# Overflow tokens taken from the regular loop, and the end stage of a hybrid encoder layer regrouped around prefetched rows and diagonal matrices

## The edit

In the overflow turns, VectorE takes the group already turned by the loop's last pass, and gathers and turns the next one afterwards. The end stage's rows (`fP`, `fS`, `gfin_b`, all of `xf`) lie over `gu_odd` and are loaded by ScalarE's queue once the last regular gate-up product is done; ScalarE also makes fifteen diagonal matrices of gates. Each tile has its own buffer `yg`, so GpSimd issues all twenty gathers at once, in the order sample tile, then tiles 0 to 3. TensorE sums three of the four rows through the diagonal matrices into PSUM; VectorE adds the fourth.

```diff
--- before.py
+++ after.py
@@ -174,8 +174,8 @@
             dn_t = experts.enter_context(nc.sbuf_tensor("down_w", [P, DNC * SLOT], F32))
             gu1_t = experts.enter_context(nc.sbuf_tensor("gu_odd", [P, GUC * SLOT], F32))
             ex_t = experts.enter_context(nc.sbuf_tensor("expert_work", [P, EX_WORDS], F32))
-        NF = 3
-        FIN_WORDS = (6 * NF + 8) * D
+        EARLY_AT = (GUC + DNC) * SLOT
+        FIN_WORDS = EARLY_AT + GUC * SLOT
         with nc.sbuf_tensor("final_work", [P, FIN_WORDS], F32) as fin_t:
             pass
         psum = ctx.enter_context(nc.psum_tensor("psum", [P, 8, 512], F32))
@@ -324,13 +324,13 @@
         brow, bias_b = ex.take(3 * QW), ex.take(3 * QW)
 
         fi = Carver(fin_t, FIN_WORDS)
-        yg = [fi.take(4 * D) for _ in range(NF)]
-        xf = [fi.take(D) for _ in range(NF)]
-        fo = [fi.take(D) for _ in range(NF)]
-        facc = fi.take(D)
+        yg = [fi.take(TOPE * D) for _ in range(T)]
+        fi.take(EARLY_AT - fi.at)
+        xf = [fi.take(D) for _ in range(T)]
         fP = [fi.take(D) for _ in range(3)]
         fS = [fi.take(D) for _ in range(3)]
         gfin_b = fi.take(D)
+        gate_diag = fi.take(T * (TOPE - 1) * P).rearrange("p (t k n) -> p t k n", t=T, k=TOPE - 1)
 
 
         sm = Carver(small, 300)
@@ -388,10 +388,11 @@
         ys_ready, ys_stored = sem("ys_ready"), [sem("ys_stored0"), sem("ys_stored1")]
         gu_added, experts_done = sem("gu_added"), sem("experts_done")
         fin_rows = sem("fin_rows")
-        fin_x = [sem(f"fin_x{n}") for n in range(NF)]
-        fin_y = [sem(f"fin_y{n}") for n in range(NF)]
+        fin_y = [sem(f"fin_y{t}") for t in range(T)]
+        diag_made, f_sum = sem("diag_made"), sem("f_sum")
         f_made, f_sq, f_var, f_sqrt, f_out = (sem(n) for n in ("f_made", "f_sq", "f_var", "f_sqrt", "f_out"))
-        f_stored = [sem(f"f_stored{n}") for n in range(NF)]
+        f_stored = sem("f_stored")
+        FIN_DMAS = 7 + T
         idx_copied = sem("idx_copied")
         pool_settled = sem("pool_settled")
         turn_settled = sem("turn_settled")
@@ -581,26 +582,12 @@
                         next_bias(j + NE, e_next)
 
 
-            sp.wait_ge(experts_done, 1)
-            for n, m in enumerate((5, 6, 7)):
-                sp.dma_start(fP[n], mod_dram[0:1, m * D:(m + 1) * D].to_broadcast([P, D])).then_inc(fin_rows, 16)
-                sp.dma_start(fS[n][0:DEC, :], mod_dram[1:2, m * D:(m + 1) * D].to_broadcast([DEC, D])).then_inc(fin_rows, 16)
-            sp.dma_start(gfin_b, a["g_final"].unsqueeze(0).to_broadcast([P, D])).then_inc(fin_rows, 16)
-
-            def load_x2(t):
-                sp.dma_start(xf[t % NF][0:ROWS[t], :], x2_dram[TOK[t]:TOK[t] + ROWS[t], :]).then_inc(fin_x[t % NF], 16)
-
-            for t in range(NF):
-                load_x2(t)
-            for t in range(T):
+            for n, t in enumerate(ORDER):
                 R = ROWS[t]
-                sp.wait_ge(f_out, t + 1)
+                sp.wait_ge(f_out, n + 1)
                 dst = y_sample[0] if t == SAMPLE else y_prompt[0, TOK[t]:TOK[t] + P, :]
-                sp.dma_start(dst, fo[t % NF][0:R, :]).then_inc(f_stored[t % NF], 16)
-                if t + NF < T:
-                    load_x2(t + NF)
-            for n in range(NF):
-                sp.wait_ge(f_stored[n], 16 * len(range(n, T, NF)))
+                sp.dma_start(dst, yg[t][0:R, 0:D]).then_inc(f_stored, 16)
+            sp.wait_ge(f_stored, 16 * T)
 
 
         @block.scalar
@@ -813,6 +800,18 @@
             with act_e.Fori(0, NE) as b:
                 for g_ in range(GB):
                     gate_sigmoid(b * GB + g_, g_)
+            act_e.wait_ge(gu_done, NE * GUC)
+            for n, m in enumerate((5, 6, 7)):
+                act_e.dma_start(fP[n], mod_dram[0:1, m * D:(m + 1) * D].to_broadcast([P, D])).then_inc(fin_rows, 16)
+                act_e.dma_start(fS[n][0:DEC, :], mod_dram[1:2, m * D:(m + 1) * D].to_broadcast([DEC, D])).then_inc(fin_rows, 16)
+            act_e.dma_start(gfin_b, a["g_final"].unsqueeze(0).to_broadcast([P, D])).then_inc(fin_rows, 16)
+            for t in ORDER:
+                act_e.dma_start(xf[t][0:ROWS[t], :], x2_dram[TOK[t]:TOK[t] + ROWS[t], :]).then_inc(fin_rows, 16)
+            for t in ORDER:
+                for k in range(1, TOPE):
+                    c = TOPE * t + k
+                    ins = sc.activation(gate_diag[:, t, k - 1, :], ident, ACT.Copy, scale=gates[:, c:c + 1])
+                ins.then_inc(diag_made, 1)
             in_sbuf(act_e, ("over",))
             n_over = act_e.value_load(over[0:1, NOV:NOV + 1], min_val=0, max_val=NOV)
             with act_e.If(n_over > 0):
@@ -826,11 +825,11 @@
             act_e.wait_ge(bias_ready, n_over + NE + 1)
             act_e.wait_ge(dn_done, (n_over + NE) * DNC)
             note(act_e, experts_done)
-            for t in range(T):
+            for n, t in enumerate(ORDER):
                 R = ROWS[t]
-                act_e.wait_ge(f_made, t + 1)
-                sc.activation(facc[0:R, :], xf[t % NF][0:R, :], ACT.Square, accum_out=ss[0:R, t:t + 1]).then_inc(f_sq, 1)
-                act_e.wait_ge(f_var, t + 1)
+                act_e.wait_ge(f_made, n + 1)
+                sc.activation(yg[t][0:R, D:2 * D], xf[t][0:R, :], ACT.Square, accum_out=ss[0:R, t:t + 1]).then_inc(f_sq, 1)
+                act_e.wait_ge(f_var, n + 1)
                 sc.activation(rr[0:R, t:t + 1], vv[0:R, t:t + 1], ACT.Sqrt).then_inc(f_sqrt, 1)
 
 
@@ -1246,55 +1245,51 @@
             n_over = dve.value_load(over[0:1, NOV:NOV + 1], min_val=0, max_val=NOV)
             with dve.If(n_over > 0):
                 with dve.Fori(0, n_over) as jj:
+                    dve.wait_ge(bias_ready, jj + NE + 1)
+                    dve.wait_ge(gu_done, (jj + NE + 1) * GUC)
+                    gated(jj + NE * GB, 0)
                     dve.wait_ge(gathered, jj * 16 + (GB * (NE + 1) + 1) * 16)
                     dve.sem_inc(turn_settled, 1)
                     v.transpose(xgT[0][:, 0], xg[:, 0:QW].rearrange("p (f k) -> p k f", k=KD)).then_inc(xgT_ready, 1)
-                    dve.wait_ge(bias_ready, jj + NE + 1)
-                    dve.wait_ge(gu_done, (jj + NE + 1) * GUC)
-                    gated(jj + NE * GB, 0)
                     dve.wait_ge(ys_stored[0], jj * 16 + (NE // 2 + 1) * (GB * 16))
                     dve.wait_ge(dn_done, (jj + NE + 1) * DNC)
                     rows_out(jj + NE * GB, 0, 0)
                     spread_bias(jj + NE + 1, jj + (NE * GB + 1))
 
 
-            dve.wait_ge(fin_rows, 16 * 7)
+            dve.wait_ge(fin_rows, 16 * FIN_DMAS)
             for x, rws in ((fP, P), (fS, DEC)):
                 order(v.scalar_tensor_tensor(out=x[2][0:rws, :], in0=x[2][0:rws, :], scalar=1.0, in1=gfin_b[0:rws, :],
                                              op0=ALU.add, op1=ALU.mult))
 
-            def combine(t):
+            def combine(n, t):
                 R = ROWS[t]
                 row = fS if t == SAMPLE else fP
-                x2, o, y = xf[t % NF][0:R, :], fo[t % NF][0:R, :], yg[t % NF]
-                dve.wait_ge(fin_y[t % NF], 64 * (t // NF + 1))
-                if t >= NF:
-                    dve.wait_ge(f_stored[t % NF], 16 * (t // NF))
-                order(v.tensor_scalar(o, y[0:R, 0:D], gates[0:R, 4 * t:4 * t + 1], None, ALU.mult))
-                for k in range(1, TOPE):
-                    order(v.scalar_tensor_tensor(out=o, in0=y[0:R, k * D:(k + 1) * D], scalar=gates[0:R, 4 * t + k:4 * t + k + 1],
-                                                 in1=o, op0=ALU.mult, op1=ALU.add))
+                x2, o = xf[t][0:R, :], yg[t][0:R, 0:D]
+                dve.wait_ge(f_sum, n + 1)
+                dve.wait_ge(fin_y[t], 16 * TOPE)
+                order(v.scalar_tensor_tensor(out=o, in0=o, scalar=gates[0:R, TOPE * t:TOPE * t + 1], in1=group(n)[0:R, :],
+                                             op0=ALU.mult, op1=ALU.add))
                 order(v.tensor_tensor(o, o, row[0][0:R, :], ALU.mult))
-                dve.wait_ge(fin_x[t % NF], 16 * (t // NF + 1))
                 v.tensor_tensor(x2, x2, o, ALU.add).then_inc(f_made, 1)
 
-            def last_norm(t):
+            def last_norm(n, t):
                 R = ROWS[t]
                 row = fS if t == SAMPLE else fP
-                x2, o = xf[t % NF][0:R, :], fo[t % NF][0:R, :]
-                dve.wait_ge(f_sq, t + 1)
+                x2, o = xf[t][0:R, :], yg[t][0:R, 0:D]
+                dve.wait_ge(f_sq, n + 1)
                 v.tensor_scalar(vv[0:R, t:t + 1], ss[0:R, t:t + 1], 1.0 / D, EPS, ALU.mult, ALU.add).then_inc(f_var, 1)
-                dve.wait_ge(f_sqrt, t + 1)
+                dve.wait_ge(f_sqrt, n + 1)
                 inv_sqrt(r3, rr, vv, slice(t, t + 1), R)
                 order(v.scalar_tensor_tensor(out=o, in0=x2, scalar=r3[0:R, t:t + 1], in1=row[2][0:R, :],
                                              op0=ALU.mult, op1=ALU.mult))
```

(39 more changed lines are left out.)

## The program it belongs to

```python
def expert_ffn(xb, w_gu, b_gu, w_dn, b_dn):
    gu = xb @ w_gu + b_gu
    gate = jnp.minimum(gu[..., :D_FF], SWIGLU_LIMIT)
    up = jnp.clip(gu[..., D_FF:], -SWIGLU_LIMIT, SWIGLU_LIMIT)
    glu = gate * jax.nn.sigmoid(gate * SWIGLU_ALPHA)
    return ((up + 1) * glu) @ w_dn + b_dn
...
    out = jax.ops.segment_sum(ys * slot_gate[:, None].astype(ys.dtype), slot_tok,
                              num_segments=n_tok + 1)[:n_tok]
...
    x = x + gt2 * moe_ffn(modulate(rms_norm(x, g_ffn), sh2, sc2), w_router, b_router, w_gu, b_gu, w_dn, b_dn)
...
def final_norm(x, c, w_mod_final, b_mod_final, g_final):
    shift, scale = adaln_params(c, w_mod_final, b_mod_final, 2)
    return modulate(rms_norm(x, g_final), shift, scale)
```

## Where the time went without the edit

| what | before |
|---|---|
| time, median of 3 runs | 1739.4 us (1730.57 to 1740.42) |
| time of the profiled execution | 1740.48 us |
| its span | 1738.8 us |
| TensorE busy | 1504.0 us (86%) |
| VectorE busy | 799.4 us (46%) |
| DMA, mean over the span | 304 GB/s |
| last regular down product's rows added, from | 1619.08 us |
| overflow turn's rows added, from | 1655.54 us |
| first end load issued, at | 1661.02 us |
| first VectorE work of the end stage, at | 1678.98 us |

### One profiled run, no edit

The page is one execution under the profiler, slowest core; times in us unless marked ns, Lnnn a source line. Parts: engine busy times, 40 slices in busy tenths (PEclk is TensorE's granted clock), DMA queues, the critical chain, the costliest instruction groups (busy, mean ns, idle before and its releaser), DMA issues.

```text
span 1738.8 us, 38016 instructions
## 1 busy us (share of the span) xinstructions
PE 1504.0 (86%) x15780; PEld 718.0 (41%) x15780; DVE 799.4 (46%) x1786; ACT 227.3 (13%) x545; POOL 276.2 (16%) x392
## 2 busy tenths in 40 slices
PE   2998889778997499999999999999999999999500
PEld 1664654555644334434344343343343333433200
DVE  1459997443335525334243343342442433533238
ACT  2141214534323000000000000000000000000001
POOL 1013202200020111211112112111121121121031
PEclk7798999655698599999999999999999999999755
DMA  9235547300085589999999999999999999997572
GB/s 348 76 120 203 194 146 245 77 1 7 1 298 206 210 347 417 419 418 421 417 420 420 418 420 419 418 421 418 418 421 419 419 420 419 419 419 285 229 272 96
DMA packets 88802, 528.70 MB, mean 304 GB/s; under 512 B 20523, under 2 KB 25789, under 8 KB 63405
## 3 DMA queue, kind: packets, MB, share of 16 engines
q1 hardware_dynamic: 57192, 471.23, 66.3%
q0 software_dynamic: 26320, 52.64, 9.3%
q10 hardware_dynamic: 5236, 4.12, 0.8%
HBM read 499.91 MB, written 27.89 MB: 304 GB/s over the span
## 4 chain that ended last, share of the span: by engine, by line
PE 63%; DMA 24%; DVE 7%; ACT 3%; issue 2%; ACTq 1%; POOL 0%; SPq 0%; POOLq 0%; DVEq 0%
PE psum L1694 22%; DMA down_w<-in_w_down 19%; PE psum L1701 18%; PE psum L1524 5%; PE psum L1662 3%; PE psum L1628 2%; PE psum L1532 2%; PE psum L1643 2%; DMA front_ring<-in_w_in 1%; DVE final_work L1275 1%; PE psum L1503 1%; PE psum L1636 1%; DMA raw_ring<-in_b_mod 1%; DMA final_work<-in_g_final 1%; DMA expert_work<-h_dram,keep 1%
## 5 line engine op out<-in xcount | busy, mean ns | idle before, releaser
L1694 PE MATMUL psum<-gu_even,expert_work 128*32 128x512 f32 x3136 | 344.0, 598 | 25.6 <-DVE expert_work L1251 16.7
L1701 PE MATMUL psum<-down_w,expert_work 128*32 128x256 f32 x6208 | 347.9, 382 | 16.6 <-DMA down_w<-in_w_down 12.4
L1694 PE MATMUL psum<-gu_odd,expert_work 128*32 128x512 f32 x3072 | 332.6, 592 | 0.0
L1192 DVE TENSOR_TENSOR expert_work<-psum,expert_work 128x512 f32<-128x512 f32 x97 | 64.4, 664 | 507.0 <-PE psum L1694 507.0
L1701 PEld LDWEIGHTS psum<-down_w,expert_work 128*32 128x32 f32 x6208 | 201.1, 110 | 177.5 <-issue 37.1
L1694 PEld LDWEIGHTS psum<-gu_even,expert_work 128*32 128x32 f32 x3136 | 103.6, 111 | 255.8 <-issue 253.3
L1438 POOL DMA_DIRECT2D ys_dram<-expert_work x97 | 70.3, 725 | 832.8 <-DVE expert_work L1207 823.9
L1694 PEld LDWEIGHTS psum<-gu_odd,expert_work 128*32 128x32 f32 x3072 | 101.3, 110 | 221.5 <-issue 218.8
L809 ACT ACTIVATE expert_work<-expert_work 128x256 f32<-128x256 f32 x97 | 40.5, 418 | 1012.6 <-DVE expert_work L1194 1012.6
L1524 PE MATMUL psum<-front_ring,work 128*128 128x512 f32 (+2 forms) x320 | 117.0, 527 | 0.0
L1432 POOL DMA_INDIRECT expert_work<-h_dram,keep x100 | 98.6, 986 | 49.6 <-POOL keep L1428 26.5
(11 more groups left out here) (309 smaller groups left out, 1212.6 us busy)
## 6 DMA issues: line engine op xcount, KB each, us to landing
gu_even<-in_w_gate_up SPq DMA_DIRECT2D x68, 2048.0 KB, 21.8
down_w<-in_w_down SPq DMA_DIRECT2D x66, 2048.0 KB, 18.8
gu_odd<-in_w_gate_up SPq DMA_DIRECT2D x64, 2048.0 KB, 22.8
front_ring<-in_w_mod SPq DMA_DIRECT2D x12, 2048.0 KB
ys_dram<-expert_work POOLq DMA_DIRECT2D x97, 128.0 KB, 14.8
front_ring<-in_w_in SPq DMA_DIRECT2D x4, 2048.0 KB
front_ring<-in_w_mod_final SPq DMA_DIRECT2D x4, 2048.0 KB
front_ring<-in_w_out SPq DMA_DIRECT2D x2, 2048.0 KB
```

The source lines that it names most:

```text
L1192: v.tensor_tensor(gu_s[g_], psum[:, g_, :], bias_b[:, 0:2 * QW], ALU.add).then_inc(gu_added, 1)
L1694: last = mm(psum[GT * u:GT * u + GT, g_, :], lhsT=xT[:, g_, k, :], rhs=w[:, :, u * QW:(u + 1) * QW], start=(k == 0), stop=(k == KD - 1))
L1701: last = mm(down_sum(g_)[GT * u:GT * u + GT, :], lhsT=actT[g_][:, k, :], rhs=dn_slot(c)[:, k % 4, u * QW:(u + 1) * QW], start=(k == 0), st ...
```

## Forecast, written ahead of the run

Down weights were to bound the overflow turn, then VectorE the end stage: stage start 1651, first sum near 1665, five tiles 38 us, last store 2.3 us, giving 1705 us; range 1695 to 1718. The gathers' own path gave 1696.

## Measured

Change in run time: -1.5%.

The kernel with the change took 1709.99 us (median; 1708.69 to 1712.96) against 1738.61 us before (now the median of four runs): 28.6 us less. The ratio of the times, estimated over all runs and not from the two medians, is 0.9847 with a 95% interval of 0.9813 to 0.9881.

A forecast was written before the change was run, and what follows sets the result against it.

The forecast's parts named there:

- the turn: Overflow turn after the last regular expert: gate-up starts while down weights land; down product ends near 1646 instead of 1655.5, 9 to 10 us saved.
- the end stage: Last stretch, row gathers to last store: starts near 1651 instead of 1661, VectorE paces it, ends at 1705 us.
- The 15.05 us for the modulation rows: VectorE's wait for these rows at the end, 15.05 us, was to go entirely.
- the sample tile's six wide matmuls: TensorE at the end stage's start: about 0.6 to 0.85 us each at the low clock, from 64 narrow ones in 9.77 us.
- The first sum: End stage: after the sample's four gathers, 3 us of landing and six wide matmuls, the first sum comes near 1665.
- 7.6 predicted: VectorE in the end stage: about 7.6 us a tile instead of 10.9, so five tiles make 38 us.
- The other side: Overflow turn and end stage: prefetch starves the down weights, gathers run at half rate, both gains vanish, 1742 us; slower given 0.01.

## Looking back

### Why the prediction was right, and where it was wrong

**The outcome.** 1705 us was predicted, with a range of 1695 to 1718 and a chance of 0.94 of faster by over 1%. The kernel took 1710.0 us against 1738.6, 1.6% less. The sign and the range held. The split did not: the turn was to bring 10 us and the end stage 24, and they brought 11.3 and 15.5 us.

**The main cause** of the measured gain is that the overflow turn takes its tokens from the regular loop, so that TensorE no longer waits for their gather. With that alone, in the kernel before, the time fell by 19.2 us (1737.1 to 1717.9), where the whole change on the same chip brought 27.0; an earlier pair of measurements gave 17.1 us. With that alone put back in the change, the kernel took 1725.4 us, 8.3 us less than the kernel before beside it (1733.8).

**The turn: right.** The prediction said that the down weights would become the floor and that the early loading of 4.6 MB of end rows (4.72 MB in the trace) would push them back, for a saving of 9 to 10 us. The turn (from the last regular down product to the adding of the overflow turn's rows) went from 36.5 to 25.2 us, 11.3 us less. The push is shown: with the end rows loaded late again the turn took 18.8 us, and with the new order alone, in the kernel before, 15.6 and 19.0 us. The Trainium skill has a rule for this in "DMA: Bandwidth & Descriptors", section "Queues, rings and completion order": each DMA engine takes turns between the queues that have work, a packet at a time. By that rule a load on a second queue delays the first queue's, and the traces agree: the down weights landed 21.3 us after the last regular product with the end rows on ScalarE's queue beside them, 13.4 and 15.1 us without.

**The 15.05 us for the modulation rows: wrong as a separate term.** The prediction took off VectorE's wait of 15.05 us for those rows in full, beside what the loading costs the turn, and beside the shorter work on VectorE. Counted from the last regular down product to the end, the late loading put back alone cost 1.5 us, the sum put back on VectorE alone 4.1 us, and both put back 21.5 us; by the times against the kernel before beside each, 5.7 to 7.3, 7.9 to 9.5 and 25.0 to 26.6 us. The terms were not independent. With the sum on TensorE, VectorE's work is short and it may start late; with the rows there early and the sum on VectorE, it starts early and may be slow. Once one of the two is there, the other adds much less. The new end stage as a whole, with its cost in the turn, is worth about 8 us: 7.8 us on top of the new order, 8.3 us without it.

**The step that failed in the sum: the sample tile's six wide matmuls at 0.6 to 0.85 us each, "at the low clock".** They took 1.73 us each at a granted clock of 0.50 (six in 10.4 us). The rate had been read from the overflow turn's gate-up product before, 64 records in 9.77 us, as sixteen sets of four narrow matmuls. But the kernel issues only 32 matmuls there (eight slices of 128 rows by four quarters): these traces have two records for each float32 matmul, as the one after has 60 records for the 30 of the end. So the row holds eight sets of 1.2 us, a factor of two. Nor was it all at the low clock. The windows before over that product, and TensorE's records of the end stage after:

```profile
core 0: us, PE busy (x) PEld busy (x) DVE busy (x) ACT busy (x) POOL busy (x), PEclk, DMA share, GB/s
1635.00:1640.00 5.00, 4.24 (x20) 1.02 (x24) 0.61 (x1) 0.00 (x0) 0.00 (x0) 0.50 0.00 0
1640.00:1645.00 5.00, 5.00 (x48) 1.40 (x40) 0.00 (x0) 0.00 (x0) 0.00 (x0) 0.89 0.00 0
```

```profile
1654.23 33.43 PE L1742 MATMUL psum<-final_work 32*32 32x512 f32 x60 [12.81 <-DMA final_work<-ys_dram,keep]
```

The clock rose after 1640 us; in that product the weight loads follow each other 0.86 us apart at first and 0.43 us apart at its end, two steps for each set. At 0.50 a set thus took 1.7 us, as the sample's matmuls did.

The end stage was predicted at 54 us (1651 to 1705) and took 62.0. The first sum came 17.3 us after the stage's start instead of 14, VectorE then idled 3.7 us for tile 0's sum, which no term had, and the rest took 40.9 us against 40.3 (7.5 us a tile, 7.6 predicted). That is 7.6 of the 8 us.

**Why 1710 and not 1713.** The stage began at 1647.4 us and not at 1651: 2.8 us of that are the unchanged part ahead, which ended earlier in this execution, and the rest is the turn's. This hid nearly half of the missed 8 us, and most of it was luck.

**The other side.** The prediction's way to a kernel no faster than before, 1742 us, was that the early end rows starve the load of the down weights and that the row gathers run at half rate. The load was delayed by 6 to 8 us (21.3 us against 13.4 and 15.1), not more; most gathers were still issued 1.24 us apart.

### What to carry to other kernels

Look first for work that the steady loop has already done for the turn behind it: here one gather less on the chain was worth more than a rebuilt end stage. Two changes that shorten the same wait, one by letting an engine start earlier and one by giving it less to do, must not be added up; work out each with the other already there. A prefetch is paid for in the stage it is moved to, so measure what it delays there, and count matmuls from the code, not records from the trace, and look up the granted clock of the same stretch, before taking a rate from a row.

### What the runs showed of the hardware

- From 1654.2 to 1668 us in the change TensorE was busy without a gap, first with 32x32 weights (the sample tile, to 1664.6 us) and then with 128x128 weights, and the granted clock stood at 0.50, the lower of its two levels (1.2 and 2.4 GHz); from 1670 us on, still in full-width matmuls, it was 1.00. With 12 us of full-width matmuls put ahead, the clock was 1.00 when the sample's six matmuls began and 0.50 from 1652 to 1655 us, behind them. The Trainium skill, "TensorE: Matmul & The Clock Gate", section "What's actually happening", says that "the default state is throttled, and activity releases the throttle"; the traces agree for the full-width matmuls, behind which the clock rose in both kernels, and differ for the sample's: TensorE was busy with them for 10.4 us at 0.50 and the clock did not rise.
- At full clock the 18 full-width matmuls of tiles 1 to 3 took 15.43 us (33.43 - 18.00), 0.857 us each for 512 columns, which is 2057 cycles at 2.4 GHz. The Trainium skill, "FP8 and Floating Point Precision", section "TensorE Precision Notes", gives four passes to a true float32 product. As an estimate from that, at one column a cycle, four times 512 columns is 2048 cycles, and the trace agrees.
- The unchanged part ahead of the experts ended up to 11 us apart from profile to profile. In three profiles the first expert product began at 603.3, 600.3 and 592.3 us, and from there to the end of the last regular down product it was 1015.7, 1015.9 and 1015.7 us. A difference of a few microseconds in the whole time can come from there; counting from a point inside the trace removes it.
- Why the down weights land 13.4 us after the last regular product in one execution of a kernel and 15.1 us in another is not explained. The later landing came with a lower clock behind it: the last 32 records ran at 1.00 after 1.12 us of idle time on TensorE, and at a mean of 0.55 after 2.84 us.
